# A two-layer encoder: attention order, load order, one wait and the last norms changed

## The edit

In the straight-line attention of TensorE the scores of the unit after next are computed behind the transposes of the current unit and ahead of the values' product of the unit before it (formerly: the scores of the next unit ahead of the transposes); ScalarE takes the exponentials of the next unit ahead of its copy of the current one. The residual `X` is loaded in four parts between the stores of group 2, not in one behind them; the group results are loaded ahead of `w_out`, the LayerNorm's factors and the router's weights. The mix transposes no longer wait for `r_out`. In the last LayerNorm tile 3 goes from VectorE to ScalarE and GpSimd, and VectorE norms tiles 5, 6 and 7 behind the sums of all tiles.

```diff
         def straight(step, begun=False):
-            for u in range(-1, TT + 1):
-                if u >= 0 or not begun:
-                    step((0, u), u + 1 < TT, 0 <= u < TT, u >= 1)
-
-        FUSED_ON_DVE = ((7,), (0, 1, 2, 3, 4, 5, 6, 7), (7,), (3, 5, 6, 7))
+            if not begun:
+                step((0, -1), True, False, False)
+            step((0, 0), True, False, False)
+            for u in range(TT + 1):
+                if u < TT:
+                    step((0, u), False, True, False)
+                if u + 2 < TT:
+                    step((0, u + 1), True, False, False)
+                if u >= 1:
+                    step((0, u), False, False, True)
+
+        FUSED_ON_DVE = ((7,), (0, 1, 2, 3, 4, 5, 6, 7), (7,), (5, 6, 7))
...
+            def residual(t):
+                sp.dma_start(X[:, t:t + 2], io["x"][t * P:(t + 2) * P].rearrange("(t p) d -> p t d", p=P)).then_inc(x_res_in, 16)
+
             for g in range(NG):
+                if g == 2:
+
+                    sp.wait_ge(act_full, PC["B"][0])
+                    sp.wait_ge(dve_full, PC["B"][1])
+                    residual(0)
                 with sp.Fori(0, TT // 2 - 2) as i:
                     store(g, (i, 0))
                     store(g, (i, 1))
+                if g == 2:
+                    residual(2)
...
                 store(g, (0, TT - 4))
+                if g == 2:
+                    residual(4)
                 store(g, (0, TT - 3))
+                if g == 2:
+                    residual(6)
...
-            sp.wait_ge(act_full, PC["B"][0])
-            sp.wait_ge(dve_full, PC["B"][1])
-            sp.dma_start(X, io["x"].rearrange("(t p) d -> p t d", p=P)).then_inc(x_res_in, 16)
-            sp.dma_start(w_out[0], io["a_w_out"][0].rearrange("(k p) n -> p k n", p=P)).then_inc(wout_in, 16)
...
-            gb_loads(0, ("ln_mix_g", "ln_mix_b"), 0)
-            router_loads(0)
-
             for b in range(2):
                 sp.wait_ge(o_stored[b], STORED_ALL)
...
             for g in range(NG):
                 sp.dma_start(merged[:, :, g], og[g].rearrange("(t p) c -> p t c", p=P)).then_inc(merge_in, 16)
+            sp.dma_start(w_out[0], io["a_w_out"][0].rearrange("(k p) n -> p k n", p=P)).then_inc(wout_in, 16)
+            gb_loads(0, ("ln_mix_g", "ln_mix_b"), 0)
+            router_loads(0)
...
                     if n > 0:
                         pe.wait_ge(mixt_act, n)
-                    if t > 4:
-                        pe.wait_ge(r_out, n - 4)
                     for c in range(4 - 2 * l):
...
                 def step(v, ahead, now, behind):
+                    if ahead:
+                        x = plus(v, 1)
...
+                        act.wait_ge(max_ready, u + 1)
...
+                            last = nc.scalar.activation(p, p, ACT.Exp, bias=neg_max[:, b, h:h + 1], scale=SCALE_A)
+                        last.then_inc(probs, 1)
                     if now:
...
-                    if ahead:
-                        x = plus(v, 1)
...
                 if l == 0:
-                    dve.wait_ge(x_res_in, 16)
+                    dve.wait_ge(x_res_in, 64)
...
                     tile_stats(i, t)
-                    if t in FUSED_ON_DVE[i]:
+                    if l == 0:
                         fused_norm(i, t)
                     if l == 0 and t == 0:
                         mem_values(1)
+                if l == 1:
+                    for t in FUSED_ON_DVE[i]:
+                        fused_norm(i, t)
```

More of the change, by code:

```diff
@@ L1368, in step @@
                 def step(v, ahead, now, behind):
+                    if ahead:
+                        x = plus(v, 1)
+                        b = x[1] % 2
+                        u = u0 + idx(x)
+                        act.wait_ge(max_ready, u + 1)
+                        for h in range(GH):
+                            p = prob[:, b, h * 256:h * 256 + w]
+                            last = nc.scalar.activation(p, p, ACT.Exp, bias=neg_max[:, b, h:h + 1], scale=SCALE_A)
+                        last.then_inc(probs, 1)
                     if now:
```

## What the kernel has to compute

```python
for i in range(DEPTH):
    proj = x @ w_in
    if i % 2 == 0:  mix = dilated_mixer(rope(q), rope(k), v)      # three groups, merged by softmax denominators
    else:           mix = mla_mixer(c_q, c_kv, k_rope, ...)
    mo = memory_attention(qm, mem, mem_w_kv[i])
    y = jnp.concatenate([mix, mo], axis=-1) @ w_out
    x = layer_norm(ALPHA * x + y, ln_mix_g[i], ln_mix_b[i])
    f = hierarchical_moe(x, ...)
    x = layer_norm(ALPHA * x + f, ln_ffn_g[i], ln_ffn_b[i])
```

## The kernel as it stood

| what | value |
| --- | --- |
| median of 3 runs | 2340.25 us (2338.24 to 2342.02) |
| the profiled execution | 2343.74 us, span 2341.9 us |
| mean granted TensorE clock | 0.964 of full speed |
| TensorE matmul busy | 2148.6 us, 92% |
| VectorE busy | 782.2 us, 33% |
| ScalarE busy | 446.2 us, 19% |
| GpSimd busy | 289.9 us, 12% |

### Profiler output for the unedited kernel

How to read it: one execution, slowest core, us unless ns; L and a number is a source line. 1 busy time by engine, 2 the same in 40 slices (tenths; PEclk the granted TensorE clock), 3 DMA queues, 4 the chain that set the end, 5 groups by cost and what they waited for, 6 DMA issues and landing times. The chain is left out here.

```text
span 2341.9 us, 39926 instructions
## 1 busy us (share of the span) xinstructions
PE 2148.6 (92%) x16423; PEld 1115.4 (48%) x16423; DVE 782.2 (33%) x1710; ACT 446.2 (19%) x916; POOL 289.9 (12%) x381
## 2 busy tenths in 40 slices
PE   8989897786999999999899999898699999999975
PEld 5655656453444444444544566654444444444422
DVE  2133333634212112112725665542522121121216
ACT  0030304321111011011224444431201110110111
POOL 0000000241111111113000000013211111111303
PEclk9999999897999999999999999999799999999997
DMA  9013103526999999997610000121589999999945
GB/s 355 12 59 122 42 1 108 186 103 244 394 390 386 393 382 391 391 379 304 245 48 1 1 1 1 51 85 45 210 338 390 384 397 388 378 388 388 378 172 215
DMA packets 97134, 535.64 MB, mean 229 GB/s; under 512 B 20848, under 2 KB 44688, under 8 KB 72080
## 3 DMA queue, kind: packets, MB, share of 16 engines
q1 hardware_dynamic: 78928, 492.32, 54.0%
q0 software_dynamic: 18112, 41.99, 5.0%
HBM read 511.21 MB, written 41.45 MB: 236 GB/s over the span
## 5 line engine op out<-in xcount | busy, mean ns | idle before, releaser
L851 PE MATMUL banks<-ring,arena 128*32 128x256 f32 (+3 forms) x10464 | 1334.4, 452 | 40.8 <-DMA ring<-in_exp_w_gu 18.0
L851 PEld LDWEIGHTS banks<-ring,arena 128*32 128x32 f32 (+2 forms) x10464 | 565.6, 124 | 754.4 <-issue 615.0
L851 PE MATMUL banks<-ring 128*128 128x512 f32 (+3 forms) x1232 | 344.3, 555 | 5.2 <-issue 3.1
L851 PEld LDWEIGHTS banks<-ring 128*128 128x128 f32 (+2 forms) x1232 | 171.1, 191 | 150.9 <-issue 140.2
L1906 DVE TENSOR_TENSOR arena<-arena,banks 128x384 f32<-128x384 f32 x65 | 36.0, 554 | 613.1 <-ACT arena L1450 603.4
L1450 ACT ACTIVATE arena<-banks 128x384 f32<-128x384 f32 x65 | 31.9, 490 | 736.9 <-PE banks L851 736.9
L786 POOL DMA_INDIRECT expert_out<-arena,scatter_idx x64 | 61.1, 955 | 828.6 <-DVE arena L1915 808.8
L1912 DVE COPY arena<-banks 32x256 f32<-32x256 f32 x130 | 55.3, 425 | 280.1 <-PE banks L851 279.2
L851 PE MATMUL banks<-arena 128*64 128x65 f32 (+5 forms) x1472 | 107.1, 280 | 12.6 <-DMA arena<-in_mem_w_kv 6.4
L743 POOL TENSOR_TENSOR arena<-arena,ln_gb 128x1024 f32<-128x1024 f32 x18 | 43.2, 2401 | 590.8 <-ACT arena L1408 590.8
L1465 ACT COPY arena<-banks 32x256 f32<-32x256 f32 x128 | 46.2, 361 | 313.7 <-PE banks L851 312.9
(11 more groups left out here) (184 smaller groups left out, 1396.7 us busy)
## 6 DMA issues: line engine op xcount, KB each, us to landing
ring<-in_exp_w_gu SPq DMA_DIRECT2D x130, 2048.0 KB, 18.2
ring<-in_exp_w_down SPq DMA_DIRECT2D x65, 2048.0 KB, 23.0
ring<-in_x_t SPq DMA_DIRECT2D x6, 2304.0 KB, 16.5
moe_in<-arena POOLq DMA_DIRECT2D x16, 512.0 KB, 3.0
arena<-expert_out SPq DMA_DIRECT2D x16, 512.0 KB, 4.4
ring<-expert_out SPq DMA_DIRECT2D x16, 512.0 KB, 5.0
ring<-in_a_w_in SPq DMA_DIRECT2D x6, 1024.0 KB, 16.8
arena<-in_a_w_in SPq DMA_DIRECT2D x4, 1024.0 KB, 15.7
```

The source lines that it names most:

```text
L851: return nc.tensor.matmul(out, lhsT, rhs, start=start, stop=stop)
```

## Forecast, written ahead of the run

TensorE was taken to set the end nearly everywhere, so its waits were the possible gain. Terms -5 + 1 + 6.5 - 5 - 11 - 5 = -18.5 us gave 2322 us, range 2312 to 2333.

## Timing with the edit

The edit saved 0.84% of the run time.

The changed kernel takes 2321.26 us (median of 5 runs, 2317.67 to 2325.93) where the kernel before takes 2340.25 us in the same comparison: a ratio of 0.9916 with a 95% interval of 0.9903 to 0.9929, so 17 to 23 us less. The profiled executions differ by more, 2343.74 against 2317.67 us, because stretches that the change does not touch also came out some 4 us shorter in that pair. The table therefore goes by stretch; every length is the difference of two starts or ends in the timelines of the two profiles. Groups 0 to 2 are the three groups of the dilated attention, and the ranks' matmul is the first of the expert stage.

A forecast was written before the change was run, and what follows sets the result against it.

The forecast's parts named there:

- the wait for the logits: Output projections, both layers: the mix transposes' six waits, 11.8 us, go and nothing takes their place; -11 us.
- The forecast gain of 5 us in groups 0 and 1: Dilated attention: scores two units ahead let groups 0 and 1 run at TensorE's own pace; about -5 us.
- The memory attention's loss: Both memory attentions: normalisation and copy get delayed, units go from 3.54 to about 4.1 us; +3.5 layer 0, +3 layer 1.
- The loads: Merge: group results loaded ahead of weights land during the memory attention, removing the 5.04 us wait; -5 us.
- 1 us for group 2: Dilated attention, group 2: held by two output stages awaiting stores, with residual loads now between these stores; +1 us.
- The last norms: Kernel's end: VectorE follows the sums to near 2324 us, then three norms; end at 2334 instead of 2338.9, -5 us.

## Looking back

### Why the time was forecast right and two of its steps were not

The forecast of 2322 us met the measured 2321.26 us, but two of its terms were wrong by about 5 and 7 us in opposite directions. That the sum came out is luck.

**The main cause: the wait for the logits, and the clock behind it.** In the two output projections TensorE waited six times, 1.97 us each, for an earlier tile's router logits, which the transposes of the mixed tokens do not need. Taking out that line alone, with nothing else changed, took the kernel from 2338.81 to 2323.70 us (ratio 0.9894 to 0.995), and the two output projections from 99.0 and 123.6 us to 90.6 and 113.8: 18.2 us. The forecast had -11 us, from the 11.8 us of idle time. The step was the right one and its size too small, since the forecast put nothing down for the clock: behind three of the six gaps TensorE ran at a lower granted clock (0.73 of full speed over the 6.4 us behind one of them, that is part of the time at 1.2 GHz in place of 2.4), and eight matmuls took 5.10 us in place of 3.60. Behind each of the three some 1.7 us were lost; the last router matmuls of the two projections, behind waits that both kernels have, took another 1.2 us longer than after the change. With the wait kept and the gap filled by eleven transposes whose results are overwritten, all those matmuls ran at full clock, and the projections were 5.5 us shorter though TensorE still waited for the same logits. So 5 to 6 of the 18 us are clock; with the change TensorE's busy time fell by 6.3 us.

**The forecast gain of 5 us in groups 0 and 1 did not come** (+0.3 and -1.0 us). The forecast took TensorE's waits for exponentials there as something that scores further ahead can remove. Two things were wrong. In the kernel before, 3.6 of the 5.4 us in group 0 (1.21 twice at the start, 1.19 at the end) and 2.9 of the 4.1 us in group 1 stand at the ends of the pipeline, where there is nothing to look ahead to; that left 3 us to gain, not 5. And the rest hangs on the stores: GpSimd writes a unit's maxima to the output stage that the unit two before it used, once that unit's store has landed, and VectorE begins the maximum two units on only behind this write. VectorE's waits for that write over the three groups rose from 7.3 to 14.9 us: VectorE came earlier to each maximum and waited longer for the stage. With four stages in place of two (and the loops of SyncE's stores and of ScalarE's steps written out) these waits were gone, group 0 went from 25.6 to 23.6 us between its first and last transposes, group 1 from 24.1 to 22.9, group 2 from 21.5 to 16.6, and the kernel took 2310.24 us (ratio 0.9844 to 0.989 to the kernel before, 0.9903 to 0.9929 for the change). In the changed kernel a store of 132 KB in groups 0 and 1 takes a median of 1.9 us from issue to landing, and one of 66 KB in group 2, with the residual's loads between, 2.4 us (2.0 before). The Trainium skill, on the page "DMA: Bandwidth & Descriptors", section "Anatomy of one DMA", puts the fixed part of a transfer at about 2 us, most of it the receipt of the last write; it does so for transfers issued by GpSimd, and these stores, issued by SyncE, agree with their 1.9 to 2.4 us.

**The memory attention's loss came as forecast in layer 0, 3.54 to 4.09 us per unit against a forecast of 4.1.** VectorE normalises the unit behind before the next maximum, and the product it waits for now stands behind a block of scores on TensorE, while ScalarE's copy stands behind the exponentials. In the changed kernel one such normalisation waited 1.28 us for the product and the maximum followed at once; before, the normalisation did not wait, and the maximum waited 0.57 us for its scores. With both reorderings undone six units took 21.2 us again, with ScalarE's alone 23.1, with none 24.5. The other 1.1 us of the stretch's 4.4 came ahead of these units. In layer 1 the loss was 1.3 us and not 3, and its size is not settled: the same new order took 35.9, 38.4 and 34.4 us there in three profiles, the old order 34.6 us in three and 33.4 in a fourth.

**The loads behaved as forecast at one end and cost at the other.** The group results were there when VectorE came to the merge: the 5.04 us of waiting went. But the residual's loads between the stores of group 2 delay the store that GpSimd's last write waits for, and the first maximum of the memory attention waits for that write. The forecast had 1 us for group 2, which came (+1.2), and nothing for this. With the old attention order and the new loads the first transposes of the memory attention waited 5.96 us, 3.53 in the kernel before: 2.4 us given back. With the loads alone put back, that maximum did not wait for GpSimd's write, and the transposes waited 2.80 us in place of 4.15. With the loads put back and the new attention order kept, the stretch from group 0's first transposes to the mix transposes was 295.8 us, 296.3 with the change: the loads' order as a whole gave nothing beside the slower attention. Without the slower attention it gave 2.5 us (294.0 against 296.5 before). In two further profiles with the old code in this stretch it took 296.3 and 296.5 us, so 2 us are well clear of its spread. With ScalarE's exponentials alone put back behind its copy it was 294.2 us, so most of what the new attention order costs up to there comes with that part.

**Net of the attention and its loads: nothing.** Of -0.7 us in groups 0 and 1, +1.2 in group 2, +4.4 in the memory attention and -5.1 at the merge remains -0.1 us before rounding, where the forecast had -5.5. This error of 5 us and that of 7 us in the output projections largely cancelled in the sum.

**The last norms went as forecast:** from the first sum to the last norm 41.4 us became 36.4. VectorE follows TensorE's sums, finishes them, and then norms three tiles; only the first of their six passes falls beside GpSimd's work and is slow (3.17 us, the others 1.28). This change was not run alone, but each of the three profiles with the old norms has 41.4 us here and each of the five with the new ones 36.4. One reading was off without entering the sum: VectorE finished 17.5 us after TensorE's sums in the kernel before, not 16.

**Not settled:** stretches in which nothing was changed differ by some us from profile to profile. Over eight profiles it took 974.6 to 979.1 us from the ranks' matmul of layer 0 to the memory attention of layer 1, and 617.8 to 622.5 us from that of layer 1 to the last sums. Undoing the attention's order gave 2314.16 us (ratio to the kernel before 0.9857 to 0.9905), which would be 7 us less than the change; the stretches show about 3. What the runs carry is that the new order, with two output stages, is no gain.

### What to carry to other kernels

Before a wait is taken as the gain of more lookahead, ask which part of it stands at the ends of the pipeline and which buffer, here an output stage and its store, closes the loop; a reordering ahead of such a loop only moves the wait. Read the granted clock and the duration of the matmuls behind a short regular gap of TensorE: removing the gap can give back more than its idle time. An engine that serves two stages in order, as VectorE does maximum and normalisation, must get its inputs in that order.

### What the runs showed of the hardware

A gap of 1.97 us in TensorE's work, once a tile, was followed in three of six cases by matmuls at a lower granted clock (0.73 over 6.4 us behind one, 5.10 us for eight matmuls where 3.60 is usual); with work in the gap and 0.53 us left idle the clock behind it was 1.00. VectorE's fused pass of 1.28 us took 3.17 us beside GpSimd's work on a tile of the same size, and four such passes in the kernel before took 1.98 to 3.18 us.
